# Norms of a two-layer trunk moved into the output and down products, span by span

### What does this kernel compute?

```python
def _rmsnorm(x, w):
    xf = x.astype(F32)
    y = xf * lax.rsqrt(jnp.mean(xf * xf, axis=-1, keepdims=True) + NORM_EPS)
    return (y * w.astype(F32)).astype(x.dtype)

for layer in range(DEPTH):                     # DEPTH = 2, D_MODEL = 1024, D_FF = 2816
    h = _rmsnorm(x, norm_mix[layer])
    x = x + mixer(h) @ w_out[layer]            # ab, then c
    h = _rmsnorm(x, norm_ffn[layer])
    gpre = h @ w_gate
    conv = causal_conv3(gpre)                  # width 3, with carried rows
    x = x + (silu(conv) * (h @ w_up)) @ w_down
return _rmsnorm(x, norm_final)
```

### What does the change do?

The residual addition, the square, the sum and the root of a span now follow each other while the product goes on.

- Output product: spans outermost (`out2_pe`). Six banks in turn; banks 7 and 6 take the sums. Behind the second row tile of a span, PE sums the span before (`sum_pe`), ACT squares each row tile behind its addition (`sq_act`), and DVE writes h of the span before in four portions between additions (`h_dve`). The last span's sum, root and h follow the product.
- Down product (`down_pe`, `down_act`, `down_dve`): the order stays row tile by row tile, but in segment 0 the last groups are reordered so that spans 0 and 1 end first (`down_order`). The sum of a finished span stands in the group that follows the span's last, behind 8 of its 22 matmuls. `DOWN_H` says behind which addition DVE writes which row tiles of h.
- Feed-forward tile f=0 takes gate and up span by span; the others as before.
- The mixer's items begin with V0, then F0. Its small set-up (`hg_first_act`, `hg_first_dve`) stands ahead of the down product's additions.
- Fences: those called "out" stand ahead of the output product, those called "ffn" ahead of the down product's additions (on PE behind its first three groups in segment 0, two in segment 1). PE no longer waits for stores at a fence. With them move the load of the convolution rows on SP, the early weight loads and the down weights from the third on, both on POOL.
- The layouts are shifted so that what the next stage writes lies clear of actT: actT takes the place at the front, c and final have their hT behind it, and all squares of a norm have one tile (sqf).

The core of the diff:

```diff
+def sum_pe(K, L, seg, idx, ci):
+    c0, n = spans(seg)[ci]
+    if ci >= 2:
+        K.pe.wait_ge(K.S["m_ln"], seg, idx, ci - 2)
+    for k in range(KT):
+        K.pe.wait_ge(K.S["m_sq"], seg, idx, ci, k)
+        ins = K.nc.tensor.matmul(K.ps[7 - ci % 2][:, 0:n], lhsT=K.onesb, rhs=L.sqf[:, k, c0:c0 + n], start=k == 0, stop=k == KT - 1)
+    ins.then_inc(K.S["m_sum"](seg, idx, ci), 1)
...
+def out2_pe(K, seg, stage, layer, first, yT):
+    for ci, (c0, n) in enumerate(sp):
+        for mo in range(KT):
...
+            if m >= 6:
+                K.pe.wait_ge(K.S["o_x"], seg, layer, m - 6)
...
+            if ci > 0 and mo == 1:
+                sum_pe(K, K.L, seg, 1 + 2 * layer, ci - 1)
+    sum_pe(K, K.L, seg, 1 + 2 * layer, len(sp) - 1)
...
+def out2_act(K, seg, layer):
...
+            K.act.wait_ge(K.S["o_x"], seg, layer, ci * KT + mo)
+            sq_act(K, seg, idx, mo, ci)
+            if ci > 0 and mo == 1:
+                rstd2_act(K, seg, idx, ci - 1)
...
+def out2_dve(K, seg, layer):
...
+            K.nc.vector.tensor_tensor(out=xv, in0=xv, in1=K.ps[out_bank(m)][:, 0:n], op=ALU.add).then_inc(K.S["o_x"](seg, layer, m), 1)
+            if ci > 0 and 2 <= mo < 6:
+                h_dve(K, seg, 1 + 2 * layer, ci - 1, 2 * mo - 4, 2 * mo - 2)
+    h_dve(K, seg, 1 + 2 * layer, len(sp) - 1, 0, KT)
...
-            K.pool.wait_ge(K.S["o_ps"], seg, layer, 2 * f * len(spans(seg)) - 1)
+            K.pool.wait_ge(K.S["o_ps"], seg, layer, KT * (len(spans(seg)) - 1) + 2 * f - 1)
...
+        order = [(u, ci) for ci in range(len(sp)) for u in range(2)] if f == 0 else [(u, ci) for u in range(2) for ci in range(len(sp))]
...
+def down_order(seg):
+    sp = range(len(spans(seg)))
+    if seg > 0:
+        return [(mo, ci) for mo in range(KT) for ci in sp]
+    return [(mo, ci) for mo in range(KT - 2) for ci in sp] + [(6, 0), (6, 1), (7, 0), (7, 1), (6, 2), (7, 2)]
...
+DOWN_H = [{20: [(0, 0, 2)], 21: [(0, 2, 6)], 22: [(0, 6, 8), (1, 0, 4)], 23: [(1, 4, 8), (2, 0, 8)]}, {14: [(0, 0, 3)], 15: [(0, 3, 8), (1, 0, 8)]}]
...
+def down_pe(K, seg, layer, L, after):
...
+        if m >= 8:
+            K.pe.wait_ge(S["f_x"], seg, layer, m - 6)
...
+            if f == 8 and m > 0:
+                for c in range(len(sp)):
+                    if down_done(seg, c) == m - 1:
+                        K.pe.wait_ge(S["f_x"], seg, layer, 1)
+                        sum_pe(K, after, seg, idx, c)
...
+        if m == len(sp) - 1:
+            fence(K, K.pe, ("ffn", seg, layer))
+    sum_pe(K, after, seg, idx, len(sp) - 1)
...
-    return [("F", 0), ("V", 0), ("F", 1), ("V", 1), ("Q", 0), ("F", 2), ("V", 2), ("Q", 1), ("T", 0), ("F", 3), ("Q", 2), ("T", 1), ("Q", 3),
+    return [("V", 0), ("F", 0), ("F", 1), ("V", 1), ("Q", 0), ("F", 2), ("V", 2), ("Q", 1), ("T", 0), ("F", 3), ("Q", 2), ("T", 1), ("Q", 3),
...
         ab_pool(K, seg)
-        ffn_early_pool(K, seg, 0)
         fence(K, q, ("out", seg, 0))
         K.L = K.layouts["ffn", seg]
+        ffn_early_pool(K, seg, 0)
         ffn_pool(K, seg, 0)
+        fence(K, q, ("ffn", seg, 0))
+        down_pool(K, seg, 0)
         hg_early_pool(K, seg)
-        fence(K, q, ("ffn", seg, 0))
```

More of the change, by code:

```diff
@@ L136, in fence @@
             q.past[step[0]] = step[1]
-    for out, v in K.plan["fence_out"][name].items():
+    for out, v in K.plan["fence_out"][name].items() if q is not K.pe else ():
         if q.past.get(out, 0) < v:
@@ new lines, in sq_act, with h_dve @@
+def sq_act(K, seg, idx, mo, ci):
+    c0, n = spans(seg)[ci]
+    K.nc.scalar.activation(out=K.L.sqf[:, mo, c0:c0 + n], in_=K.xT[:, mo, c0:c0 + n], func=AF.Square).then_inc(K.S["m_sq"](seg, idx, ci, mo), 1)
+def h_dve(K, seg, idx, ci, first, end):
+    nwo = CL["nw"][0] + idx * 8
+    c0, n = spans(seg)[ci]
+    K.dve.wait_ge(K.S["m_rs"], seg, idx, ci)
+    for k in range(first, end):
+        K.nc.vector.scalar_tensor_tensor(out=K.L.hT[:, k, c0:c0 + n], in0=K.xT[:, k, c0:c0 + n], scalar=K.consts[:, nwo + k:nwo + k + 1],
+                                         in1=K.L.rs2[:, c0:c0 + n], op0=ALU.mult, op1=ALU.mult).then_inc(K.S["m_h"](seg, idx, ci, k), 1)
@@ new lines, in out_bank, with out_last @@
+def out_bank(m):
+    return m % 6
+def out_last(seg, bank):
+    return max(m for m in range(KT * len(spans(seg))) if out_bank(m) == bank)
+def out2_pe(K, seg, stage, layer, first, yT):
+    sp = spans(seg)
+    for ci, (c0, n) in enumerate(sp):
+        for mo in range(KT):
+            wait_slot(K, K.pe, stage, seg, first + mo // 2)
+            w = K.ring[(first + mo // 2) % RING].rearrange("p (g k n) -> p g k n", g=2, k=KT)
+            m = ci * KT + mo
+            if m >= 6:
+                K.pe.wait_ge(K.S["o_x"], seg, layer, m - 6)
+            for k in range(KT):
+                ins = K.nc.tensor.matmul(K.ps[out_bank(m)][:, 0:n], lhsT=w[:, mo % 2, k, :], rhs=yT[:, k, c0:c0 + n],
+                                         start=k == 0, stop=k == KT - 1)
+            ins.then_inc(K.S["o_ps"](seg, layer, m), 1)
+            if ci > 0 and mo == 1:
+                sum_pe(K, K.L, seg, 1 + 2 * layer, ci - 1)
+    sum_pe(K, K.L, seg, 1 + 2 * layer, len(sp) - 1)
@@ L283, in ffn_pe @@
             for k in range(KT):
-                if f == 0:
+                if f == 0 and u == 0:
                     K.pe.wait_ge(S["m_h"], seg, 1 + 2 * layer, ci, k)
[L286 to L293, removed]
@@ new lines, in down_pe @@
+        for f in range(FT):
+            if mo == 0:
+                K.pe.wait_ge(S["f_act"], seg, layer, f, ci)
+            if f == 8 and m > 0:
[3 more added lines that the diff above has]
+                        sum_pe(K, after, seg, idx, c)
+            ins = K.nc.tensor.matmul(K.ps[b][:, 0:n], lhsT=w[:, f, :], rhs=L.actT[:, f, c0:c0 + n], start=f == 0, stop=f == FT - 1)
+        ins.then_inc(S["f_down"](seg, layer, mo, ci), 1)
@@ new lines, in down_pe, with down_act, down_dve @@
+        if m == len(sp) - 1:
+            fence(K, K.pe, ("ffn", seg, layer))
+    sum_pe(K, after, seg, idx, len(sp) - 1)
+def down_act(K, seg, layer):
+    idx = 2 + 2 * layer
+    for m, (mo, ci) in enumerate(down_order(seg)):
+        for c in range(len(spans(seg))):
+            if down_done(seg, c) == m - 1:
+                rstd2_act(K, seg, idx, c)
+        K.act.wait_ge(K.S["f_x"], seg, layer, m)
+        sq_act(K, seg, idx, mo, ci)
+    rstd2_act(K, seg, idx, len(spans(seg)) - 1)
+def down_dve(K, seg, layer):
+    for m, (mo, ci) in enumerate(down_order(seg)):
+        c0, n = spans(seg)[ci]
+        K.dve.wait_ge(K.S["f_down"], seg, layer, mo, ci)
+        K.nc.vector.tensor_tensor(out=K.xT[:, mo, c0:c0 + n], in0=K.xT[:, mo, c0:c0 + n], in1=K.ps[down_bank(m)][:, 0:n], op=ALU.add).then_inc(
+            K.S["f_x"](seg, layer, m), 1)
+        for part in DOWN_H[seg].get(m, ()):
+            h_dve(K, seg, 2 + 2 * layer, *part)
```

171 lines of the change are left out of this document (84 added, 87 removed).

### What does the profiler show before the change?

The page is one execution under the profiler, slowest core; times in us unless marked ns, Lnnn a source line. Parts: engine busy times, 40 slices in busy tenths (PEclk is TensorE's granted clock), DMA queues, the critical chain, the costliest instruction groups (busy, mean ns, idle before and its releaser), DMA issues.

```text
span 2479.1 us, 33113 instructions; the slowest of 8 cores (2465.5 to 2479.1 us)
## 1 busy us (share of the span) xinstructions
PE 2013.1 (81%) x10953; PEld 1079.8 (44%) x10953; DVE 1201.8 (48%) x2424; ACT 980.8 (40%) x1881; POOL 328.0 (13%) x442
## 2 busy tenths in 40 slices
PE   2476877999897777779999486589998877689995
PEld 0243653666453356536665133234443433334442
DVE  6867444663353334446641477346622434446622
ACT  2245314662254331226530355335514545335511
POOL 4835000000010110000000005000000111100000
PEclk9887677999998675589999598689998988589997
DMA  6051553432421124334425740434323312034322
GB/s 143 18 109 50 124 117 65 76 61 42 78 52 26 35 73 111 107 72 69 69 36 93 235 77 1 90 69 76 58 49 67 66 26 35 18 67 77 60 49 90
DMA packets 118069, 175.61 MB, mean 71 GB/s; under 512 B 14720, under 2 KB 86528, under 8 KB 117120
## 3 DMA queue, kind: packets, MB, share of 16 engines
q0 software_dynamic: 27360, 105.92, 25.2%
q1 hardware_dynamic: 82096, 63.38, 9.0%
q10 hardware_dynamic: 8448, 4.20, 0.6%
HBM read 246.02 MB, written 32.76 MB: 112 GB/s over the span
## 4 chain that ended last, share of the span: by engine, by line
PE 62%; DVE 14%; ACT 10%; issue 6%; DMA 4%; POOL 3%; SPq 0%; DVEq 0%; ACTq 0%; POOLq 0%
PE ps L292 13%; PE ps L286 13%; PE ps L309 12%; PE ps L1912 5%; PE ps L1564 5%; DVE arena L225 3%; ACT arena L190 3%; PE ps L2310 2%; PE ps L753 2%; PE ps L1903 2%; DVE Shg L2221 1%; PE ps L1253 1%; PE ps L2128 1%; PE ps L2127 1%; DVE arena L795 1%
## 5 line engine op out<-in xcount | busy, mean ns | idle before, releaser
L286 PE MATMUL ps<-arena 128*128 128x384 bf16 (+2 forms) x1760 | 347.5, 348 | 11.4 <-DVE arena L225 8.7
L292 PE MATMUL ps<-arena 128*128 128x384 bf16 (+2 forms) x1760 | 335.5, 347 | 0.0
L309 PE MATMUL ps<-arena 128*128 128x384 bf16 (+2 forms) x1760 | 315.0, 342 | 0.5 <-DMA arena<-wd 0.5
L190 ACT ACTIVATE arena<-xT 128x384 bf16<-128x384 f32 (+2 forms) x200 | 90.7, 540 | 419.9 <-DVE xT L399 314.2
L286 PEld LDWEIGHTS ps<-arena 128*128 128x128 bf16 x1760 | 173.0, 98 | 171.4 <-issue 35.3
L1912 PE MATMUL ps<-arena 128*128 128x384 bf16 (+2 forms) x960 | 211.6, 378 | 33.8 <-DVE arena L1983 17.3
L292 PEld LDWEIGHTS ps<-arena 128*128 128x128 bf16 x1760 | 174.3, 99 | 147.0 <-issue 8.8
L309 PEld LDWEIGHTS ps<-arena 128*128 128x128 bf16 x1760 | 172.1, 98 | 142.7 <-issue 1.0
L374 DVE SCALAR_TENSOR_TENSOR arena<-arena,consts_sb 128x512 f32<-128x512 f32 (+2 forms) x176 | 131.9, 750 | 189.3 <-ACT arena L344 189.3
L225 DVE SCALAR_TENSOR_TENSOR arena<-xT,consts_sb,arena 128x384 bf16<-128x384 f32 (+5 forms) x200 | 135.6, 757 | 125.6 <-ACT arena L203 125.6
L399 DVE TENSOR_TENSOR xT<-xT,ps 128x384 f32<-128x384 f32 (+2 forms) x80 | 47.6, 594 | 264.2 <-PE ps L309 264.2
(11 more groups left out here) (249 smaller groups left out, 2540.7 us busy)
## 6 DMA issues: line engine op xcount, KB each, us to landing
arena<-wgu POOLq DMA_DIRECT2D x88, 512.0 KB, 5.1
arena<-wd POOLq DMA_DIRECT2D x32, 704.0 KB, 7.0
arena<-wc POOLq DMA_DIRECT2D x32, 512.0 KB, 6.9
arena<-wab POOLq DMA_DIRECT2D x20, 512.0 KB, 13.0
arena<-wo POOLq DMA_DIRECT2D x16, 512.0 KB, 6.8
arena<-hg SPq DMA_DIRECT2D x32, 256.0 KB, 3.3
hg_s<-arena SPq DMA_DIRECT2D x32, 256.0 KB, 2.5
arena<-ret SPq DMA_DIRECT2D x16, 256.0 KB, 4.3
```

The costliest lines, as they stand in the source:

```text
L190: K.nc.scalar.activation(out=K.L.sq2[ci % 2][:, k, 0:n], in_=K.xT[:, k, c0:c0 + n], func=AF.Square).then_inc(K.S["m_sq"](seg, idx, ci, k), 1)
L286: ins = nc.tensor.matmul(K.ps[ci][:, 0:n], lhsT=w[:, 0, k, :], rhs=L.hT[:, k, c0:c0 + n], start=k == 0, stop=k == KT - 1)
L292: ins = nc.tensor.matmul(K.ps[3 + ci][:, 0:n], lhsT=w[:, 1, k, :], rhs=L.hT[:, k, c0:c0 + n], start=k == 0, stop=k == KT - 1)
L309: ins = nc.tensor.matmul(K.ps[b][:, 0:n], lhsT=w[:, f, :], rhs=L.actT[:, f, c0:c0 + n], start=f == 0, stop=f == FT - 1)
```

### How fast was the old version?

| | us |
|---|---|
| median of 3 runs | 2633.59 |
| lowest and highest | 2483.98, 2693.56 |
| profiled execution | 2480.64 |
| span of its slowest core (core 3) | 2479.1 |
| spans of the eight cores | 2465.5 to 2479.1 |
| PE busy | 2013.1 (81%) |
| DVE busy | 1201.8 (48%) |
| ACT busy | 980.8 (40%) |
| POOL busy | 328.0 (13%) |

### Faster or slower?

The edit saved 5.3% of the run time.

| | before | after |
|---|---|---|
| median of 4 runs, us | 2558.78 | 2404.34 |
| lowest and highest | 2477.31, 2693.56 | 2349.48, 2590.32 |
| profiled execution | 2480.64 | 2350.12 |
| spans of the eight cores | 2465.5 to 2479.1 | 2333.1 to 2348.6 |
| PE busy, slowest core | 2013.1 (81%) | 1943.4 (83%) |

Ratio of after to before: 0.9473, 95% interval 0.9417 to 0.9528, so faster by more than 2%. Single runs of either kernel can be over 100 us longer because one die, or both, is granted a lower clock; the ratio and all that follows leave such runs out. Forecast 2354, profiled execution 2350.1: 127 us were forecast, 130.5 came. That the sum is so close is partly luck, since by stage the gain lies between 1.5 us under and 4.3 us over its forecast, and these misses offset each other.

A forecast was written before the change was run, and what follows sets the result against it. TensorE, 62% of the chain, was taken as the bound, with eight norms waiting for whole products. Gains 78.0 + 11.6 + 14.2 + 12 + 11.1 = 127 us take 2480.6 to 2354; own range 2335 to 2385, overall 2325 to 2425.

The forecast's parts named there:

- Output boundaries: Norms behind the four output products: 100.3 us lost before, mostly hidden inside the products after, gaining 78.0 us.
- G: Segment 1's second output product into its feed-forward: 20.8 us lost before, 5.8 after; forecast gain 15.0 us.
- E: Segment 1's first output product into its feed-forward: 21.7 us lost before, 5.8 after; forecast gain 15.85 us.
- F: Segment 1's down product into the second mixer: forecast gain 14.2 us, bounds 10.0 to 16.0.
- the chain wins back: Mixer behind B and F: of five or six us F0's chain lacks against PE, about 4 regained, an estimate.
- B: Segment 0's down product into the second mixer: forecast gain 11.6 us, after 1.6 us of weight wait.
- The wait for the last weights: End of segment 0's down products: weights needed two products after their load is asked for, not three; 1.6 us wait.
- D: Segment 0's final norm, into the next segment: forecast gain 12 us, with earlier stores giving up to 3 us more.
- H: Segment 1's final norm, to the kernel's end: 22.9 us before, 11.7 after; forecast gain 11.1 us.
- Rival 2: Inside the products: new work isn't hidden, additions wait behind h and banks run dry; 2402 us, chance 0.12.
- Rival 3: At B, F and D: mixer and x keep their own pace, so these give nothing; 2392 us, chance 0.08.
- Rival 1: In the dense products: the clock falls as pauses go and takes the gain back; 2567 us, chance 0.06.

The follow-up runs named there:

- e3: The kernel after with the output norm's squares, sums, roots and h behind the whole output product again; the four output stages together 44 us longer than after.
- e10: e3 with the conv state also loaded only when the product has ended and copied ahead of the squares; segment 0's output stages 9.6 and 9.9 us over e3.
- e11: The kernel after with f=0 in the old order, gate of all spans, then up of all spans; the four output stages together 9.0 us longer.
- e12: The kernel after with span 0 of the second column tile ahead of span 1 of the first in segment 1; E 2.1 us shorter, G 0.7.
- e1: The kernel after with F0 ahead of V0 again in the second group of four heads only; F 2.2 us longer, B 2.6.
- e6: The kernel after with segment 0's down products column tile by column tile to the end again; B 0.2 us shorter, D 4.2 longer.
- e7: The kernel after with a one-column Ln ahead of layer 1's down-product squares, so the table load comes early; H 1.2 us shorter, D 0.8.

### Why was the prediction right, and where it missed?

**Output boundaries (78.0; measured 77.2).** The step held: sums cost 1.3 us each in the product, the tail with DVE's backlog was 2.6 us for 2.75, f=0 ran 7.37 for 7.38. e3 and e10 show two parts, 44 us of norm and 19.5 of conv load, e11 a third, the 9 us of the order of f=0. At G, and in six cores at E, the stall that h causes is 2.2 to 2.4 us at 1.00, about the 2.1 forecast. Only in cores 3 and 5 did the clock fall at E as well, right behind these waits and to the lower level, 0.50 for 3.4 us (in core 5 from 1575.12); f=0 took 10.7 and 10.8 us there for 6.9 of work. (The 4.1 us named in the expectation of e12 are core 5's.) E gained 14.6 for 15.85. The forecast was read from core 3, in which f=0 of E took 15.2 us in before, the most of all cores; the median core took 14.6. That is 0.6 of the 1.25; what else is missing lies in the tail, 2.3 us for 1.95, and in the two lengths of the product. G gained 15.5 for 15.0.

**Down products into the mixer.** At F the term was mis-sized: 14.2 for 18.5. The first scan came 9.9 us sooner, as forecast (10.0). What failed is the 4 us that "the chain wins back": it won 4.8 by the second scan, 6.0 by the third and fourth, 6.9 by the first state update, and the second group's order, which the prediction passed over although `hg_items` serves both groups, gave about 2 more (e1). The bound of 16.0 was too low for the same reason. At B the first scan came 7.3 sooner (9.2 less 1.6 forecast), the fourth 12.4, and the stage gained 13.8 for 11.6; what the second group gave there is not clear of noise. The wait for the last weights was there, 2.25 and 1.94 us in core 5 (median of the cores, against e6, 1.4 and 1.9) for 1.6.

**Final norms.** D gained 10.5 (11.7 by the mean) for 12, H 10.0 for 11.1. The last h at D ended 7.5 us behind the product, 7.2 forecast. Counted from the product's start it came 10.6 us sooner, and so did the request for x (104.8, now 94.2): the stores of y that begin inside the product gave none of the 3 us that they might have. The step that failed at H is one left out: the table load of 1.28 us ahead of the first root, which delays the three h and so the last addition. e7 shows its price, 1.2. The Trainium skill (ScalarE: Activation LUTs, What ACT_TABLE_LOAD costs) gives 1.28 us for the load and 1.38 for a drain with it. The trace agrees on the first; ACT's wait for the sum ahead of the root is 2.02 us with the load and 2.04 without, so no drain beyond that wait showed here.

**Rivals.** Rival 2 (work not hidden, 2402) falls: the down product of segment 1 grew from 75.8 to 77.5 us, one sum of 1.73, and without the weight wait (e6) that of segment 0 from 81.0 to 83.6, two sums of 1.3. h in the product lengthened nothing. Rival 3 (mixer and x keep their pace, 2392) falls: B, D and F gave 42.8 us, and the first square of the next x came 10.8 us sooner. Rival 1 (clock, 2567) falls for the profiled execution: by the records the feed-forwards behind f=0 stand at 1.00 in all eight cores, as in before. Its sign, PEclk under 0.95 inside the products, was no test for the output products, which the prediction took with the others: they stood at 0.90 to 0.95 in core 3 of before already, and stand at 0.92 to 1.00 over the cores of after. What the moved fences cost wasn't tested by itself; the page shows no sign of it, since gate and up never wait for weights and the output products wait 16.4 us in sum, 15.9 before.

**The range.** The lower end that the prediction gives for its own forecast, 2335, doesn't come out of the terms it names: no backlog (3), no weight wait (1.6), D at 15 (3), B and F by PE (3.1) take 2354 to about 2343.

### What carries over to other kernels?

A norm behind a product costs its whole chain (squares, sum, root, multiplications) and what else is queued ahead of it; done by spans inside the product it costs its matmuls and the last span's tail. Most of that could be counted here from durations that the old trace held; the largest miss, 4.3 us at F, was in a term that had been estimated and not counted. One core's trace can hold a stall that most cores don't have: look at all of them before a term is blamed. When an order is swapped, look for every place that reads the same list, and write out the chain to the end rather than estimate what it wins back. Moving a load out of the way of one transfer puts it in the way of the next: follow the queue to its next customer first.
